# Last norms of an encoder layer begun on sums without the last two experts, whose rows are gathered and scattered in turn

## The chip, the cores and the metric

The kernel runs on one core of one Trainium2 chip. Times are device microseconds of one execution; an engine's name is written PE (TensorE), DVE (VectorE), ACT (ScalarE), POOL (GpSimd) and SP (SyncE, which here only issues transfers).

## What is computed

One encoder layer over two sequences of 512 tokens with 1024 features: two kinds of attention, a gated merge, a layer norm, and then a mixture of 16 experts of which each token uses two, followed by the last layer norm. Only the end matters here:

```python
x = layer_norm(ALPHA * x + merged @ w_out, ln1_g, ln1_b)
y = jnp.zeros((b * s, d), F32)
for e in range(N_EXPERTS):
    a, u = jnp.split(t @ w_ei[e], 2, axis=-1)
    y = y + gate[:, e:e + 1] * ((jax.nn.silu(a) * u) @ w_eo[e]).astype(F32)
return layer_norm(ALPHA * x + moe, ln2_g, ln2_b)
```

## The kernel before

Tokens are sorted by expert into slots of 256 rows, and the experts run two by two (`pair`, b = 0 and 1; z = 2 pair + b numbers them, 0 to 15). Weights come in six chunks of 128x2048 f32 per expert, loaded by SP into four buffers `moe_raw`; ACT copies each into a high half (`moe_hi`), DVE, or POOL for chunk 2 (`POOL_C`), subtracts to get the low half (`moe_lo`), and PE makes three matmuls of every product of halves. POOL gathers each expert's rows (`x_rows`), PE turns them, and the result goes, weighted by the gate, into `y_sb[b]`, from where POOL scatters it with an accumulating transfer into `token_sums` in HBM (`expert_dmas`, L651 to L683). The semaphores `y_out[b]` tell that such scatters have landed.

Each expert has two halves of its hidden width. For a half, ACT computes the silu and DVE the gated product `h_full` (`gated_half`), PE turns it by four transposes (L1043), ACT and DVE split the turned activations into high and low (`acts_hi`, `acts_lo`, tile `hT`), and PE multiplies with the chunks 4 and 5. PE's own order in an expert is: chunks 0 to 2, transposes of the first half (they wait for its `h_full`), chunk 3, a part of chunk 4, transposes of the second half, the rest.

The last expert (z = 15) is not scattered. The core works like this at the end, and nothing reorders it: each engine takes its instructions in the written order, and semaphores join them.

- SP (L543 to L554) loads the norm's gain and offset (`ln2p`, shown as `ln_params`), waits until the last scatter into buffer 0 (z = 14) has landed, and loads the sums of all 1024 tokens as eight tiles of 128x1024 (`sum_tile`, in `moe_raw`), 512 KB each. When DVE has finished a tile it is written to the output.
- POOL (L692 to L727): it waits for the same landing. A tiny addition (`bear`, `wait_bearer`) bears each such set of waits. Then it gathers from `token_sums` the rows that the last expert has (`last_rows`, two transfers in `x_rows[0]`), computes the ten reciprocal roots of the variances (`rstd`, two small instructions each, in the order of `ROOTS`), and scatters the two finished row tiles over the output, after all eight sum tiles have been written there.
- ACT (`measure`, L1371 to L1385) gets a tile's mean and squared deviation: two passes over the tile and a small copy. Tile 0 is measured by DVE (`statistics`).
- DVE (L1893 to L1936) normalises (`normalize`, two instructions of 128x1024, the first waiting for the root), and adds the last expert's result from PSUM to the gathered rows (`add_last`) before they are measured.

A token of the last expert is so normalised twice: once with an incomplete sum, once right, and the second row overwrites the first.

## Time and profile before

| | us |
|---|---|
| median of 3 runs (lowest, highest) | 1349.81 (1349.29, 1351.34) |
| the profiled execution, its own time | 1348.48 |
| its span, first to last instruction | 1346.8 |
| PE busy | 1259.4 (94%) |
| DVE, ACT, POOL busy | 700.6, 621.4, 352.9 |

The profile is one execution. Busy shares are means over the whole span. What the end of the kernel is worth is read from the order of time there: a row of the timeline gives start and length of an instruction (or of several merged ones), and in brackets how long its engine had been idle before it and what ended that.

### The profile page before, as it was taken

The numbers are of one execution on the slowest core, as the hardware profiler recorded it, in microseconds if no ns is written. First come the engines' busy times: TensorE is split into PE (matmuls) and PEld (weight loads), VectorE is DVE, ScalarE is ACT, GpSimd is POOL, SyncE is SP. The second block draws the span as 40 slices with busy tenths as digits, with TensorE's granted clock in tenths as the row PEclk, the third lists the DMA queues.
The fourth block names the chain that finished last, engine by engine and source line by source line (L and its number), as shares of the span: only waits on it lengthen the run. The fifth ranks groups of instructions, "written<-read, shape, count | busy, mean of one in ns | idle before, by whom it ended". The sixth has DMA issues, their size and how long they took to land.

```text
span 1346.8 us, 19106 instructions
## 1 busy us (share of the span) xinstructions
PE 1259.4 (94%) x7182; PEld 1031.7 (77%) x7183; DVE 700.6 (52%) x890; ACT 621.4 (46%) x844; POOL 352.9 (26%) x306
## 2 busy tenths in 40 slices
PE   5999899999999999999999999589999999989992
PEld 4888867788878888956788878567788788878871
DVE  4233367322476333266522365768755765776456
ACT  4222476432233322276532231667754665775445
POOL 0532000000120332000000020148743746585333
PEclk9999999999999999999999999589999999999996
DMA  6742200023363322200012544469977978898553
GB/s 218 255 145 94 94 1 2 1 94 123 128 235 113 122 94 94 95 32 1 1 63 85 187 151 171 129 226 312 339 263 211 299 230 295 262 354 274 178 180 153
DMA packets 63521, 212.33 MB, mean 158 GB/s; under 512 B 12390, under 2 KB 12902, under 8 KB 62647
## 3 DMA queue, kind: packets, MB, share of 16 engines
q1 hardware_dynamic: 49052, 178.24, 38.4%
q0 software_dynamic: 11808, 24.59, 7.1%
q10 hardware_dynamic: 2592, 8.53, 1.6%
q8 instruction: 50, 0.82, 0.2%
q14 instruction: 19, 0.16, 0.0%
HBM read 199.00 MB, written 34.25 MB: 173 GB/s over the span
## 4 chain that ended last, share of the span: by engine, by line
PE 83%; DVE 7%; ACT 4%; issue 3%; POOL 1%; DMA 1%; ACTq 0%; SPq 0%; DVEq 0%; POOLq 0%
PE banks L736 22%; PE banks L738 22%; PE banks L737 22%; PE banks L902 2%; PE banks L866 2%; PE banks L937 2%; DVE moe_lo L1444 2%; PE banks L1019 2%; PE banks L944 2%; PE banks L877 1%; POOL gated L606 1%; PE banks L770 1%; PE banks L1043 1%; DVE h_full L1842 1%; PE banks L1005 1%
## 5 line engine op out<-in xcount | busy, mean ns | idle before, releaser
L1463 DVE TENSOR_TENSOR wlo<-raw,whi 128x2048 fp32r<-128x2048 f32 (+1 forms) x52 | 116.0, 2231 | 184.3 <-ACT whi L1135 184.3
L1292 ACT ACTIVATE moe_hi<-moe_raw 128x2048 fp32r<-128x2048 f32 x96 | 183.7, 1918 | 48.1 <-PE banks L738 31.9
L1444 DVE TENSOR_TENSOR moe_lo<-moe_raw,moe_hi 128x2048 fp32r<-128x2048 f32 x81 | 183.7, 2290 | 19.5 <-ACT moe_hi L1292 19.4
L736 PE MATMUL banks<-xT,whi 128*128 128x512 f32 x448 | 175.9, 393 | 0.0
L737 PE MATMUL banks<-xT,whi 128*128 128x512 f32 x448 | 175.3, 391 | 0.0
L738 PE MATMUL banks<-xT,wlo 128*128 128x512 f32 x448 | 175.3, 391 | 0.0
L606 POOL TENSOR_TENSOR gated<-gated,kqv 128x512 f32<-128x512 f32 x16 | 25.3, 1598 | 496.7 <-DVE kqv L1605 496.7
L736 PE MATMUL banks<-moe_lo,xeh 128*128 128x512 f32 x368 | 146.6, 398 | 5.4 <-DVE moe_lo L1444 2.3
L736 PE MATMUL banks<-wlo,xT 128*128 128x256 f32 (+1 forms) x448 | 135.4, 302 | 13.0 <-DVE wlo L1463 13.0
L738 PE MATMUL banks<-moe_hi,xel 128*128 128x512 f32 x368 | 144.9, 394 | 0.0
L737 PE MATMUL banks<-moe_hi,xeh 128*128 128x512 f32 x368 | 144.7, 393 | 0.0
L1135 ACT ACTIVATE whi<-raw 128x2048 fp32r<-128x2048 f32 (+1 forms) x52 | 95.9, 1845 | 97.5 <-PE banks L738 89.8
L738 PE MATMUL banks<-whi,xT 128*128 128x256 f32 (+1 forms) x448 | 134.6, 300 | 0.0
L737 PE MATMUL banks<-whi,xT 128*128 128x256 f32 (+1 forms) x448 | 134.5, 300 | 0.0
L736 PEld LDWEIGHTS banks<-xT,whi 128*128 128x128 f32 x448 | 84.8, 189 | 18.3 <-issue 0.9
L736 PEld LDWEIGHTS banks<-wlo,xT 128*128 128x128 f32 x448 | 86.8, 194 | 15.3 <-issue 12.6
L738 PEld LDWEIGHTS banks<-xT,wlo 128*128 128x128 f32 x448 | 84.7, 189 | 17.8
L737 PEld LDWEIGHTS banks<-xT,whi 128*128 128x128 f32 x448 | 84.8, 189 | 17.5
L737 PEld LDWEIGHTS banks<-whi,xT 128*128 128x128 f32 x448 | 86.8, 194 | 2.6
L738 PEld LDWEIGHTS banks<-whi,xT 128*128 128x128 f32 x448 | 86.7, 193 | 2.6
L736 PEld LDWEIGHTS banks<-moe_lo,xeh 128*128 128x128 f32 x368 | 70.0, 190 | 21.5 <-issue 4.4
L664 POOL TENSOR_TENSOR moe_lo<-moe_raw,moe_hi 128x2048 fp32r<-128x2048 f32 x15 | 69.3, 4617 | 48.8 <-ACT moe_hi L1292 48.6
(273 smaller groups left out, 2321.5 us busy)
## 6 DMA issues: line engine op xcount, KB each, us to landing
moe_raw<-in_expert_w SPq DMA_DIRECT2D x192, 512.0 KB
raw<-in_front_w SPq DMA_DIRECT2D x104, 512.0 KB, 4.9
toeplitz_rows<-bias_rows POOLq DMA_DIRECT2D x4, 1152.0 KB, 13.0
kqv<-in_x_turned SPq DMA_DIRECT2D x8, 512.0 KB, 7.6
pt<-in_x SPq DMA_DIRECT2D x2, 2048.0 KB, 10.2
x_rows<-pt ACTq DMA_DIRECT2D x8, 512.0 KB, 2.7
token_sums<-pt ACTq DMA_DIRECT2D x8, 512.0 KB, 3.7
moe_raw<-token_sums SPq DMA_DIRECT2D x8, 512.0 KB, 8.7
```

The lines of the kernel that those rows point to most:

```text
L606: nc.gpsimd.tensor_tensor(gated[:, n, :], gated[:, n, :], sg[:, n, :], ALU.add).then_inc(summed, 1)
L664: nc.gpsimd.tensor_tensor(moe_lo[m % SPLIT_E], moe_raw[m % RAW_E], moe_hi[m % SPLIT_E].bitcast(F32), ALU.subtract).then_inc(e_lo_pool, 1)
L736: mm(dst, left[0], right[1], start=first, stop=False)
L737: mm(dst, left[0], right[0], start=False, stop=False)
L738: return mm(dst, left[1], right[0], start=False, stop=last)
L866: last = mm(bank[score_bank(p, v)][:, :], qA[halves[v], m, t * P:(t + 1) * P], kA[halves[v], :], start=True, stop=True)
L902: last = nc.tensor.transpose(bank[v][:, j * P:(j + 1) * P], src[:, j * P:(j + 1) * P], ident)
L937: last = mm(dst[v], vA[:, j, v, :], turned[p % 2][v][0][:, j * P:(j + 1) * P], start=(j == 0), stop=(j == 3))
L1135: A(view(w_slot(c)[0], shape), view(raw[c % 2], shape), ACT.Copy).then_inc(w_hi, 1)
L1292: A(moe_hi[m % SPLIT_E], moe_raw[m % RAW_E], ACT.Copy).then_inc(e_hi, 1)
L1444: V.tensor_tensor(moe_lo[m % SPLIT_E], moe_raw[m % RAW_E], moe_hi[m % SPLIT_E].bitcast(F32), ALU.subtract).then_inc(lo_sem(m % ECH), 1)
L1463: V.tensor_tensor(view(lo, shape), view(raw[c % 2], shape), view(hi, shape).bitcast(F32), ALU.subtract).then_inc(w_split, 1)
```

## The change

The sums are read earlier: SP waits only for the scatters into buffer 1 (z = 13) and loads the eight tiles as buffers come free: two into `y_sb[1]`, the others into `moe_raw` 0 to 2 behind the low halves that read them. They lack the last two experts. The scatter of z = 14 waits for all eight loads, so that it changes nothing that is being read. The rows of z = 14 (`prev`) are gathered after that scatter beside those of z = 15 (`last`), all four tiles are measured and normalised, and the output gets first the eight sum tiles, then the rows of `prev`, then, when these have landed, those of `last`. There are twelve tiles to norm in place of ten, and four gathers and four output scatters in place of two and two. DVE and ACT take norms and measurements between the steps of the last expert, in another order than before.

```diff
-MEASURED_BY_ACT = [1, 2, 3, 4, 5, LAST, 6, 7, LAST + 1]
+MEASURED_BY_ACT = [1, 2, 3, 4, 5, 6, 7, LAST, LAST + 1, LAST + 2, LAST + 3]
...
-        sum_tile = [moe_raw[j // 2][:, (j % 2) * D:(j % 2 + 1) * D] for j in range(NT)]
+        sum_tile = [(y_sb[1], moe_raw[0], moe_raw[1], moe_raw[2])[j // 2][:, (j % 2) * D:(j % 2 + 1) * D] for j in range(NT)]
...
-        fin_mv, fin_scale, fin_neg = [place(n, 2 * (NT + 2)) for n in ("fin_mv", "fin_scale", "fin_neg")]
-        out_ids, out_part_ids = place("out_ids", 2, I32), place("out_part_ids", 6, I32)
+        fin_mv, fin_scale, fin_neg = [place(n, 2 * (NT + 4)) for n in ("fin_mv", "fin_scale", "fin_neg")]
+        out_ids, out_part_ids = place("out_ids", 4, I32), place("out_part_ids", 12, I32)
...
-        last_rows = [x_rows[0][:, c * D:(c + 1) * D] for c in range(2)]
+        last_rows = [x_rows[1 - b][:, c * D:(c + 1) * D] for b in range(2) for c in range(2)]
...
             last = last_pair * 2 + 1
-            for a in range(2):
-                c = (ECH - 1, POOL_C)[a]
-                sp.wait_ge(lo_sem(c), lo_by(last, c))
-                sp.dma_start(ln2p[:, a * D:(a + 1) * D], (ln2_g, ln2_b)[a][0].partition_broadcast(P)).then_inc(ln2_in, 16)
-            sp.wait_ge(y_out[0], passes * (NE // 2) * 32)
+            sp.wait_ge(y_out[1], last_pair * 32 + 32)
             for j in range(NT):
+                if j == 2:
+                    sp.wait_ge(lo_sem(POOL_C), lo_by(last, POOL_C))
+                elif j in (4, 6):
+                    sp.wait_ge(lo_sem(j // 2 + 1), lo_by(last, j // 2 + 1))
                 sp.dma_start(sum_tile[j], acc_d[j * P:(j + 1) * P, :]).then_inc(sum_in[j], 16)
+                if j == 1:
+                    sp.wait_ge(e_used, last * ECH - ECH + SPLIT_E + XCH)
+                    for a in range(2):
+                        sp.dma_start(ln2p[:, a * D:(a + 1) * D], (ln2_g, ln2_b)[a][0].partition_broadcast(P)).then_inc(ln2_in, 16)
             for j in range(NT):
                 sp.wait_ge(f_last, j + 1)
                 sp.dma_start(out_v[j // TT, :, j % TT], sum_tile[j]).then_inc(f_out, 16)
...
+                if sums:
+                    for j in range(NT):
+                        pool.wait_ge(sum_in[j], 16)
                 bear(2).then_inc(bearer_ready, 1)
                 for c in range(2):
...
             pair = last_pair
-            expert_dmas(pair, 0, False)
+            expert_dmas(pair, 0, False, True)
...
             pool.wait_ge(y_out[1], pair * 32 + 32)
             pool.wait_ge(rows_in[0], pair * 32 + 32)
             pool.wait_ge(scatter_ids_in[1], pair * 16 + 16)
+            pool.wait_ge(rows_T, pair * 8 + 16)
             bear(1).then_inc(last_ready, 1)
             pool.wait_ge(last_ready, 1)
-            for c in range(2):
+            for c, signal in ((0, prev_in), (1, prev_in), (2, last_in), (3, last_in)):
                 nc.gpsimd.indirect_dma_start(
                     out=last_rows[c], out_offset=None, in_=acc_d[:, :],
-                    in_offset=bass.IndirectOffsetOnAxis(ap=scatter_ids[1][:, SLOT_W * c:SLOT_W * c + 1], axis=0),
-                    bounds_check=MAXTOK - 1, oob_is_err=False).then_inc(last_in, 16)
+                    in_offset=bass.IndirectOffsetOnAxis(ap=scatter_ids[c // 2][:, SLOT_W * (c % 2):SLOT_W * (c % 2) + 1], axis=0),
+                    bounds_check=MAXTOK - 1, oob_is_err=False).then_inc(signal, 16)
...
             pool.wait_ge(eps_ready, 1)
             for j in ROOTS:
                 rstd(j)
-            pool.wait_ge(ids_turned, 1)
+            pool.wait_ge(ids_turned, 2)
             pool.wait_ge(f_out, 16 * NT)
-            for c in range(2):
-                pool.wait_ge(last_normed, c + 1)
+            for c, ready, n, signal in ((0, prev_normed, 1, prev_out), (1, prev_normed, 2, prev_out),
+                                        (2, last_normed, 1, last_out), (3, last_normed, 2, last_out)):
+                pool.wait_ge(ready, n)
+                if c == 2:
+                    pool.wait_ge(prev_out, 32)
                 nc.gpsimd.indirect_dma_start(
                     out=out.rearrange("s n d -> (s n) d"), out_offset=bass.IndirectOffsetOnAxis(ap=out_ids[:, c:c + 1], axis=0),
-                    in_=last_rows[c], in_offset=None, bounds_check=MAXTOK - 1, oob_is_err=False).then_inc(last_out, 16)
+                    in_=last_rows[c], in_offset=None, bounds_check=MAXTOK - 1, oob_is_err=False).then_inc(signal, 16)
             pool.wait_ge(last_out, 32)
...
                 total, square = fin_mv[:, 2 * j + 1:2 * j + 2], fin_scale[:, j:j + 1]
                 if j < NT:
                     act.wait_ge(sum_in[j], 16)
+                elif j < NT + 2:
+                    act.wait_ge(prev_in, 32)
                 else:
-                    act.wait_ge(last_added, 2 * (j - NT) + 2)
+                    act.wait_ge(last_added, 2 * (j - NT) - 2)
                 if n > 0:
                     act.wait_ge(f_square, n)
                 A(fin_scratch, tile, ACT.Copy, accum_out=total).then_inc(f_sum, 1)
...
                 A(fin_scratch, tile, ACT.Square, bias=fin_neg[:, j:j + 1], accum_out=square).then_inc(f_square, 1)
             z = last_pair * 2 + 1
+            measure(1)
+            measure(2)
             gated_half(z, 0)
+            measure(3)
             acts_hi(z, 0)
-            measure(1)
+            measure(4)
             gated_half(z, 1)
-            measure(2)
+            measure(5)
             acts_hi(z, 1)
-            for j in MEASURED_BY_ACT[2:]:
+            for j in MEASURED_BY_ACT[5:]:
                 measure(j)
...
                 chain(V.scalar_tensor_tensor(tile, tile, fin_neg[:, j:j + 1], ln2p[:, 0:D], ALU.add, ALU.mult))
                 V.scalar_tensor_tensor(tile, tile, fin_scale[:, j:j + 1], ln2p[:, D:2 * D], ALU.mult, ALU.add).then_inc(signal, 1)
-            dve.wait_ge(scatter_ids_in[1], pair * 16 + 16)
-            ids = scatter_ids[1].rearrange("p (c a) -> p c a", a=SLOT_W)[:, :, 0]
-            parts = [out_part_ids[:, 2 * i:2 * i + 2] for i in range(3)]
-            V.tensor_scalar(parts[0], ids, 3 * SEQ, None, ALU.bitwise_and)
-            V.tensor_scalar(parts[1], ids, P - 1, 2, ALU.bitwise_and, ALU.logical_shift_left)
-            chain(V.tensor_scalar(parts[2], ids, 7, TT - 1, ALU.logical_shift_right, ALU.bitwise_and))
-            chain(V.tensor_tensor(parts[0], parts[0], parts[1], ALU.bitwise_or))
-            V.tensor_tensor(out_ids, parts[0], parts[2], ALU.bitwise_or).then_inc(ids_turned, 1)
-
-            gated_half(z, 0)
-            acts_lo(z, 0)
             dve.wait_ge(sum_in[0], 16)
             statistics(0)
+            dve.wait_ge(scatter_ids_in[1], pair * 16 + 16)
+            for b in range(2):
+                ids = scatter_ids[b].rearrange("p (c a) -> p c a", a=SLOT_W)[:, :, 0]
+                parts = [out_part_ids[:, 6 * b + 2 * i:6 * b + 2 * i + 2] for i in range(3)]
+                V.tensor_scalar(parts[0], ids, 3 * SEQ, None, ALU.bitwise_and)
+                V.tensor_scalar(parts[1], ids, P - 1, 2, ALU.bitwise_and, ALU.logical_shift_left)
+                chain(V.tensor_scalar(parts[2], ids, 7, TT - 1, ALU.logical_shift_right, ALU.bitwise_and))
+                chain(V.tensor_tensor(parts[0], parts[0], parts[1], ALU.bitwise_or))
+                V.tensor_tensor(out_ids[:, 2 * b:2 * b + 2], parts[0], parts[2], ALU.bitwise_or).then_inc(ids_turned, 1)
+
+            def add_last(c):
+
+                dve.wait_ge(y_last, c + 1)
+                rows = last_rows[2 + c]
+                for d in range(2):
+                    col = slice(d * 512, (d + 1) * 512)
+                    V.scalar_tensor_tensor(rows[:, col], bank[4 + 2 * c + d][:, :], slot_gate(1, c), rows[:, col],
+                                           ALU.mult, ALU.add).then_inc(last_added, 1)
+
             dve.wait_ge(ln2_in, 32)
             normalize(0, f_last)
+            gated_half(z, 0)
+            normalize(1, f_last)
+            normalize(2, f_last)
+            acts_lo(z, 0)
+            normalize(3, f_last)
+            normalize(4, f_last)
             gated_half(z, 1)
-            normalize(1, f_last)
+            normalize(5, f_last)
             acts_lo(z, 1)
-
-            def add_last(c):
-
-                dve.wait_ge(y_last, c + 1)
-                for d in range(2):
-                    col = slice(d * 512, (d + 1) * 512)
-                    V.scalar_tensor_tensor(last_rows[c][:, col], bank[4 + 2 * c + d][:, :], slot_gate(1, c), last_rows[c][:, col],
-                                           ALU.mult, ALU.add).then_inc(last_added, 1)
-
-            normalize(2, f_last)
-            normalize(3, f_last)
+            normalize(6, f_last)
+            normalize(7, f_last)
             dve.wait_ge(last_in, 32)
             add_last(0)
-            normalize(4, f_last)
-            normalize(5, f_last)
+            normalize(NT, prev_normed)
             add_last(1)
-            normalize(6, f_last)
-            normalize(7, f_last)
+            normalize(NT + 1, prev_normed)
             for c in range(2):
-                normalize(NT + c, last_normed)
+                normalize(NT + 2 + c, last_normed)
 R_MEMBER = 4 * NE
```

On POOL, from the bearer ahead of the scatter of z = 14 to the first roots, before (`y_sb_116` is `y_sb[0]`, `x_rows_109` and `x_rows_110` are `x_rows[0]` and `x_rows[1]`, a row with ALU work on `fin_scale` is half a root):

```order
L649 TENSOR_TENSOR wait_bearer<-wait_bearer 128x1 [waits scatter_ids_in0,y_dve,y_act]
L679 DMA token_sums<-y_sb_116,slot_ids 1024x1024 x2
L692 ISA
L649 TENSOR_TENSOR wait_bearer<-wait_bearer 128x1 [waits rows_in0,y_out1,scatter_ids_in1,y_out0,bearer_ready]
L700 DMA x_rows_109<-token_sums,slot_ids 128x1024 [waits last_ready]
L700 DMA x_rows_109<-token_sums,slot_ids 128x1024
L710 ISA
L710 TENSOR_SCALAR fin_scale<-fin_mv 128x1 [waits f_var,eps_ready]
L715 TENSOR_TENSOR fin_scale<-fin_scale,small 128x1 [waits f_scaled]
```

and now:

```order
L654 TENSOR_TENSOR wait_bearer<-wait_bearer 128x1 [waits sum_in3,sum_in2,sum_in4,sum_in1,sum_in5,sum_in0,sum_in6,scatter_ids_in0,sum_in7,y_dve,y_act]
L687 DMA token_sums<-y_sb_116,slot_ids 1024x1024 x2
L700 ISA
L705 ISA [waits rows_in0,y_out1,scatter_ids_in1,y_out0,bearer_ready]
L654 TENSOR_TENSOR wait_bearer<-wait_bearer 128x1 [waits rows_T]
L709 DMA x_rows_110<-token_sums,slot_ids 128x1024 [waits last_ready]
L709 DMA x_rows_110<-token_sums,slot_ids 128x1024
L709 DMA x_rows_109<-token_sums,slot_ids 128x1024 x2
L719 ISA
L719 TENSOR_SCALAR fin_scale<-fin_mv 128x1 [waits f_var,eps_ready]
L724 TENSOR_TENSOR fin_scale<-fin_scale,small 128x1 [waits f_scaled]
```

The bearer has eight waits more and two gathers stand more ahead of the roots; the roots stand behind the wait for `y_out0` in both.

On DVE, from the first gated product of the last expert to the second, before (L1842 is `h_full`, L1848 the low half of the turned activations, L1896 and L1897 one norm):

```order
L1842 TENSOR_TENSOR h_full<-silu,banks 128x512 [waits silu_done]
L1848 TENSOR_TENSOR hT_115<-banks,hT_96 128x512 [waits h_hi]
L1887 BN_STATS fin_stats<-moe_raw_89 128x6 [waits sum_in0]
L1887 BN_STATS fin_stats<-moe_raw_89 128x6
L1889 BN_AGGR fin_mv<-fin_stats 128x2 [waits f_step]
L1891 TENSOR_SCALAR fin_neg<-fin_mv 128x1 [waits f_var]
L1896 SCALAR_TENSOR_TENSOR moe_raw_89<-moe_raw_89,fin_neg,ln_params 128x1024 [waits f_root,ln2_in,f_step]
L1897 SCALAR_TENSOR_TENSOR moe_raw_89<-moe_raw_89,fin_scale,ln_params 128x1024 [waits f_step]
L1840 REGISTER_ALU
L1842 TENSOR_TENSOR h_full<-silu,banks 128x512 [waits silu_done,h_turned]
```

and now, from the first norm on, which follows the statistics of tile 0 and the turned ids (L1859 is `h_full`, L1865 the low half of activations, L1913 and L1914 one norm):

```order
L1913 SCALAR_TENSOR_TENSOR y_sb_117<-y_sb_117,fin_neg,ln_params 128x1024 [waits f_root,ln2_in]
L1914 SCALAR_TENSOR_TENSOR y_sb_117<-y_sb_117,fin_scale,ln_params 128x1024 [waits f_step]
L1857 ISA
L1858 REGISTER_ALU [waits h_turned]
L1859 TENSOR_TENSOR h_full<-silu,banks 128x512 [waits silu_done]
L1913 SCALAR_TENSOR_TENSOR y_sb_117<-y_sb_117,fin_neg,ln_params 128x1024 [waits f_root]
L1914 SCALAR_TENSOR_TENSOR y_sb_117<-y_sb_117,fin_scale,ln_params 128x1024 [waits f_step]
L1913 SCALAR_TENSOR_TENSOR moe_raw_89<-moe_raw_89,fin_neg,ln_params 128x1024 [waits f_root]
L1914 SCALAR_TENSOR_TENSOR moe_raw_89<-moe_raw_89,fin_scale,ln_params 128x1024 [waits f_step]
L1865 TENSOR_TENSOR hT_115<-banks,hT_96 128x512 [waits h_hi]
L1913 SCALAR_TENSOR_TENSOR moe_raw_89<-moe_raw_89,fin_neg,ln_params 128x1024 [waits f_root]
L1914 SCALAR_TENSOR_TENSOR moe_raw_89<-moe_raw_89,fin_scale,ln_params 128x1024 [waits f_step]
```

The first norm, with its wait for a root (`f_root`), now stands ahead of the first product; behind it come two norms, the low half, two more norms (of which the first one is shown from its start), and then the second product.

## Rows read from the trace of the kernel before

**Rows 1.** The page's part 4, the chain that ended last, by engine

```profile
PE 83%; DVE 7%; ACT 4%; issue 3%; POOL 1%; DMA 1%; ACTq 0%; SPq 0%; DVEq 0%; POOLq 0%
```

**Rows 2.** Windows: span of time, its length, each engine's busy us (instructions), clock, DMA, GB/s

```profile
1280.00:1300.00 20.00, 20.00 (x90) 16.50 (x89) 9.14 (x11) 5.59 (x5) 4.45 (x3) 1.00 0.33 81
...
1320.00:1347.00 27.00, 1.97 (x9) 1.28 (x7) 17.11 (x16) 10.39 (x21) 9.07 (x12) 0.60 0.30 119
```

**Rows 3.** Timeline of POOL: start us, us, engine, line, operation, [idle before <-releaser]

```profile
1253.51 3.67 POOL L679 DMA_INDIRECT token_sums<-y_sb,slot_ids  x1 [1.54 <-issue]
...
1287.72 0.18 POOL L649 TENSOR_TENSOR wait_bearer<-wait_bearer 128x1 f32<-128x1 f32 x1 [11.93 <-ACT y_sb L1363]
...
1288.41 1.61 POOL L679 DMA_INDIRECT token_sums<-y_sb,slot_ids  x1 [0.51 <-issue]
...
1300.59 0.19 POOL L649 TENSOR_TENSOR wait_bearer<-wait_bearer 128x1 f32<-128x1 f32 x1 [7.61 <-issue]
...
1301.59 1.08 POOL L700 DMA_INDIRECT x_rows<-token_sums,slot_ids  x1 [0.81 <-POOL wait_bearer L649]
...
1302.97 1.03 POOL L700 DMA_INDIRECT x_rows<-token_sums,slot_ids  x1 [0.30 <-issue]
...
1305.98 0.25 POOL L710 TENSOR_SCALAR fin_scale<-fin_mv 128x1 f32<-128x1 f32 x1 [1.98 <-DVE fin_mv L1889]
...
1338.90 0.98 POOL L724 DMA_INDIRECT out_dram<-x_rows,out_ids  x1 [1.17 <-DVE x_rows L1897]
```

**Rows 4.** Timeline of DVE, same columns, in the last two experts and behind

```profile
1282.52 2.29 DVE L1444 TENSOR_TENSOR moe_lo<-moe_raw,moe_hi 128x2048 fp32r<-128x2048 f32 x1 [0.60 <-ACT moe_hi L1292]
...
1289.25 2.29 DVE L1444 TENSOR_TENSOR moe_lo<-moe_raw,moe_hi 128x2048 fp32r<-128x2048 f32 x1 [1.68 <-ACT moe_hi L1292]
...
1297.57 0.69 DVE L1842 TENSOR_TENSOR h_full<-silu,banks 128x512 f32<-128x512 f32 x1 [5.41 <-ACT silu L1339]
...
1307.03 1.29 DVE L1896 SCALAR_TENSOR_TENSOR moe_raw<-moe_raw,fin_neg,ln_params 128x1024 f32<-128x1024 f32 x1 [1.05 <-POOL fin_scale L715]
...
1309.56 0.68 DVE L1842 TENSOR_TENSOR h_full<-silu,banks 128x512 f32<-128x512 f32 x1
...
1336.79 1.28 DVE L1897 SCALAR_TENSOR_TENSOR x_rows<-x_rows,fin_scale,ln_params 128x1024 f32<-128x1024 f32 x1
```

**Rows 5.** Timeline of PE, same columns, in the last expert

```profile
1302.19 0.60 PE L1043 MATMUL banks<-ident,h_full 128*128 128x128 f32 x4
...
1310.29 0.66 PE L1043 MATMUL banks<-ident,h_full 128*128 128x128 f32 x4 [0.64 <-DVE h_full L1842]
...
1313.41 0.50 PE L736 MATMUL banks<-moe_lo,hT 128*128 128x512 f32 x1 [1.08 <-DVE hT L1848]
...
1321.57 0.40 PE L738 MATMUL banks<-moe_hi,hT 128*128 128x512 f32 x1
```

**Rows 6.** Windows, columns as in rows 2, for what the DMA engines moved

```profile
1239.40:1244.10 4.70, 4.70 (x28) 3.95 (x27) 2.19 (x4) 3.37 (x4) 1.14 (x3) 1.00 0.69 222
...
1290.00:1296.60 6.60, 6.60 (x31) 5.47 (x30) 2.09 (x6) 0.00 (x0) 2.68 (x2) 1.00 0.93 222
...
1297.00:1300.40 3.40, 3.40 (x17) 2.82 (x16) 0.69 (x1) 0.54 (x1) 0.00 (x0) 1.00 0.09 30
```

**Rows 7.** Timeline of ACT: the starts of two measurements, one behind the other

```profile
1314.59 1.06 ACT L1381 ACTIVATE fin_scratch<-moe_raw 128x1024 f32<-128x1024 f32 x1
...
1317.34 1.06 ACT L1381 ACTIVATE fin_scratch<-moe_raw 128x1024 f32<-128x1024 f32 x1
```

**Rows 8.** Windows, columns as in rows 2, for PE's matmuls and its clock

```profile
885.00:888.00 3.00, 3.00 (x8) 2.32 (x8) 0.00 (x0) 0.00 (x0) 0.00 (x0) 0.50 0.70 249
...
889.00:892.00 3.00, 3.00 (x15) 2.49 (x14) 0.00 (x0) 1.92 (x1) 2.02 (x2) 1.00 0.32 74
...
1325.00:1326.00 1.00, 0.00 (x0) 0.00 (x0) 1.00 (x2) 1.00 (x2) 1.00 (x1) 0.58 0.37 148
```

**Rows 9.** L724, POOL's scatters of finished rows into the output: issue to landing

```profile
DMA to landing us min/median/max: 2.6/3.0/3.5
```

7 lines of the change are left out of this document (4 added, 3 removed).

## The prediction

> **What bounds the kernel now.** I read the chain of waits first: 83% of it is TensorE (PE), and only its last stretch belongs to other engines [rows 1]. The windows say where that stretch begins: PE is busy 20.00 of 20 us up to 1300, and 1.97 in the 27 us from 1320 on [rows 2]. So the diff can pay in two places: PE's few stalls before its last matmul, which starts at 1321.57 and ends at 1321.97, and the 24.8 us behind it in which VectorE (DVE), ScalarE (ACT) and GpSimd (POOL) finish the norms. Everything up to about 1268 is the same code on every engine. The reader is to see in the engines' own order of time what each is doing while the last expert runs: POOL waits from the scatter of the expert before it (1288.41) to 1300.59 and then gathers [rows 3], DVE has its first product ready long before PE needs it (1297.57 against 1302.19) [rows 4, 5], and only from 1304 on does anybody touch the norms.
>
> **What is moved early, and what hides it.** Six of the eight sum tiles go to buffers that the low halves of the last expert's weights still read. The last two loads follow the low half that starts at 1282.52 and takes 2.29 us, so they are issued at 1284.8 [rows 4]. A pair of 512 KB weight loads fills the window 1239.4 to 1244.1 (222 GB/s times 4.7 us is 1.04 MB), issue and landing together [rows 6]: tile 7 lands at about 1289.5. The DMA engines are only 0.33 busy from 1280 to 1300 [rows 2], so the loads cost nobody anything. ACT measures two tiles ahead of its silu (2.75 us each, the pitch of two measurements [rows 7]); it is busy 5.59 of the 20 us there [rows 2], so 5.5 more cost nothing. DVE's statistics, turned ids and later its norms cost only what they stand in front of.
>
> **POOL's new wait, and the order behind it.** The scatter of the last-but-one expert now waits for all eight loads: its bearer instruction goes from 1287.72 to about 1289.6, **+1.9 us**. Behind it stands what stood there before: wait until that scatter has landed, a bearer, the gathers, and only then the roots. From bearer to bearer it took 1300.59 - 1287.72 = 12.9 us [rows 3]; I carry that over: 1302.5. It could be 2 us more (a scatter issued beside a low half on DVE took 3.67 us, this one 1.61, and the new one begins beside the low half of 1289.25) or 2 us less (the loads of the norm's parameters, which ran beside it, are gone from there) [rows 3, 4]. Then four gathers in place of two: the first 1.0 us after the bearer, each next 1.38 later, the last 1.08 long: POOL is free at 1302.5 + 1.0 + 4.1 + 1.1 = 1308.7 instead of 1304.0.
>
> **Who is behind that on DVE.** Before, DVE computed the gated product of the last expert (h_full) and then its first norm. Now the norm of tile 0 stands ahead of h_full and needs POOL's first root. From the start of that root to the start of the norm it took 1307.03 - 1305.98 = 1.05 us, from there to the next product 1309.56 - 1307.03 = 2.53 [rows 3, 4], from that to PE's transposes 1310.29 - 1309.56 = 0.73 [rows 5]. So: 1308.7 + 0.1 + 1.05 + 2.53 + 0.73 = 1313.1. PE wanted to make these transposes at 1302.19, and has nothing else that it may do. **+10.9 us**, the large term. It contains the 1.9 of above.
>
> **The clock.** After PE's last matmul the granted clock fell in the window 1325 to 1326 (0.58), that is, from 2.4 to 1.2 GHz, 3 to 4 us after work stopped. Elsewhere, behind another pause, PE ran 8 matmuls in the 3 us from 885 at 0.50 and 15 in the 3 us from 889 at 1.00 [rows 8]. A stall of 11 us falls into this; some 3.5 us of resumed work at half speed lose half of themselves: **+1.75**. The lower end is 0, if the clock held.
>
> **The second product and the rest of PE.** Between the two products DVE used to have one norm, a low half of activations and some statistics. Now it has four norms and the low half: 0.6 + 4 x 2.6 + 0.7 = 11.7 us, so the second product starts at 1312.4 + 11.7 = 1324.1 and its transposes at 1324.8. Without waiting PE would be there 1310.29 - 0.64 - 1302.19 = 7.5 us after the first ones [rows 5], plus 1.75: 1322.3. A stall of 2.5 in place of 0.64, **+1.9**. Next, the last norm ahead of the activations' low half waits for its measurement (silu when PE's last chunk has ended, six matmuls of 0.23 before 1322.3, so 1320.9 and 0.5 for itself; 2.75; a root 1.05: 1325.3), then 2.6 and 0.7: 3.9 us from transposes to matmuls instead of 1313.41 - 1310.29 = 3.1 [rows 5]: **+0.8**. A second fall of the clock costs 0 to 1.7; I take **+0.9**. PE ends 10.9 + 1.75 + 1.9 + 0.8 + 0.9 = 16.2 us later, at 1338.2.
>
> **The tail.** Behind PE's end DVE has the second addition (1.4), three norms of gathered rows (2.6 each) and, before the addition, the rest of what PE's lateness let it do. By the measurements (2.75 each, chained on ACT) norm 7 ends at 1334.8, the first addition at 1336.9, norm 8 at 1339.5, the second addition at 1340.9. The last measurement ends at 1343.7, its root at 1344.8; DVE itself ends at 1348.7, 10.5 us behind PE instead of 1338.07 - 1321.97 = 16.1 [rows 4, 5]. That is the gain of the change, 5.6 us. But POOL now writes in two rounds: first scatter 0.83 behind the root (as 1338.90 stood behind 1338.07), 1345.6; second 1347.0; landed 3.0 us later [rows 3, 9], at 1350.0; the last expert's at 1350.8 and 1352.2. So 3.5 us pass from DVE's end to the last issue in place of 0.8: 2.7 are given back. From the last issue to the end of the span it is 1346.8 - 1338.9 = 7.9: **1360.1**.
>
> **The sum.** 16.2 - 5.6 + 2.7 = +13.3 us on a span of 1346.8. The profiled execution's own time is 1348.48, 1.7 above its span, which gives 1361.8; it was itself 1.3 below the median of the three runs shown, 1349.81. Measured against that median: **1363.1 us**, 1.0% slower.
>
> **Rivals.** (a) *The scatter lands much sooner when alone.* For: from 1297 to 1300.4 the DMA engines are 0.09 busy, and from 1290 to 1296.6 they are 0.93 busy, partly with the norm's 1 MB of parameters, which at that window's 222 GB/s is 4.7 us [rows 6]. Against: the wait ended 3.4 us after traffic had nearly stopped, so not all of it is bytes. If all 4.7 us go, every step from the first root on moves with them: +8.6, 1358.4. The Trainium skill (DMA: Bandwidth & Descriptors, on the anatomy of one DMA) fits a DMA issued from GpSimd with 2.0 us plus its bytes at 436 GB/s. As an estimate 1 MB would have landed 4.4 us after the issue at 1288.41; the trace shows 12.2 us to the next bearer, and against that the sum goes by the trace. By the rule the sum would be about +5.5, still slower.
> (b) *The other side: faster.* If POOL came to the first root by about 1294, norms 0 to 3 (10.4 us) would fit where DVE idles (busy 9.14 of the 20 us to 1300 [rows 2], 5.41 in a piece before its product [rows 4]), PE would lose even its old stalls of 0.64 and 1.08 and end at 1320.2; 14.0 us to the last issue as above and 7.9 more give 1342.1, -4.7: 1345.1. It decides at 1294, but the scatter alone is issued at 1288.4 and POOL stands behind its landing.
> (c) *No change.* The root comes just in time for h_full (by about 1299), but four norms between the products still hold PE 2 to 3 us twice, and the two rounds of writes eat the tail's gain: about +1, 1351. It needs POOL free 9 us sooner than I have it.
> (d) *More than I count.* POOL's small operations and scatters beside a busy DVE took up to twice their shortest time, the clock falls at both stalls, the second round of writes waits longer: +18 to +21, 1368 to 1371.
>
> **Numbers.** Forecast 0.77, (a) 0.09, (b) 0.02, (c) 0.03, (d) 0.09. The forecast's own range by the bounds above (2 us either way for the landing, 0 to 0.8 more for the clock, 1.5 for the roots) is 1359.5 to 1367; with (a) and the beginning of (d) the range is 1358 to 1368.5. Faster by over 0.2% (2.7 us, about what a measurement of this kernel can tell from no change) 0.02, within it 0.03, slower 0.95.
>
> **What would show it.** In the profile of the changed kernel: POOL's bearer before the scatter near 1289.6 and the one before the gathers near 1302.5; the first norm on DVE at 1309.8 with a wait on POOL of 10 us or more and h_full behind it at 1312.4; PE's transposes idle about 11 us with h_full as the releaser; a granted clock of 0.50 for some 3.5 us behind; PE's end at 1338; two pairs of scatters into the output, 3 to 4 us apart. It is wrong if h_full is there before 1303, or if POOL's first root comes before the gathers' wait has ended.

## The result and the profile after

The changed kernel takes 1360.18 us (median of 4 runs, 1359.13 to 1363.37) against 1349.98 (4 runs, 1349.29 to 1351.34): a ratio of 1.0081, with a 95% interval of 1.0065 to 1.0097, so 0.8% slower. Its profiled execution took 1360.88 us, with a span of 1359.2 against 1346.8.

The page's chain of waits, which before gave PE 83% [rows 1], is followed back here through the last 4% only and says nothing on the bound. The windows do (columns as in rows 2):

```profile
1280.00:1300.00 20.00, 20.00 (x89) 16.49 (x89) 10.81 (x19) 12.88 (x19) 4.24 (x5) 1.00 0.56 169
1320.00:1335.60 15.60, 12.06 (x46) 9.23 (x46) 11.49 (x12) 13.33 (x27) 5.85 (x10) 0.89 0.34 135
1335.60:1359.20 23.60, 0.00 (x0) 0.00 (x0) 10.09 (x9) 3.99 (x8) 8.32 (x8) 0.57 0.12 48
```

PE is still full up to 1300, and the early loads (DMA 0.56 busy instead of 0.33 [rows 2]) cost it nothing. But it now works until 1335.6 rather than 1322, and 23.6 us of tail still follow. What PE waits for, from its timeline in the last expert (L1055 the transposes of `h_full`, L748 to L750 the three matmuls of a product; columns as in rows 3):

```profile
1309.34 1.12 PE L1055 MATMUL banks<-ident,h_full 128*128 128x128 f32 x4 [6.82 <-DVE h_full L1859]
...
1320.60 0.66 PE L1055 MATMUL banks<-ident,h_full 128*128 128x128 f32 x4 [1.05 <-DVE h_full L1859]
...
1325.56 0.79 PE L748 MATMUL banks<-moe_lo,hT 128*128 128x512 f32 x1 [2.91 <-DVE hT L1865]
...
1335.17 0.40 PE L750 MATMUL banks<-moe_hi,hT 128*128 128x512 f32 x1
```

The first transposes came at 1302.19 before, the second at 1310.29, and the last matmul at 1321.57 [rows 5]. DVE's timeline says whom PE waited for:

```profile
1289.43 2.29 DVE L1461 TENSOR_TENSOR moe_lo<-moe_raw,moe_hi 128x2048 fp32r<-128x2048 f32 x1 [1.68 <-ACT moe_hi L1304]
...
1306.08 1.28 DVE L1913 SCALAR_TENSOR_TENSOR y_sb<-y_sb,fin_neg,ln_params 128x1024 f32<-128x1024 f32 x1 [11.39 <-POOL fin_scale L724]
...
1308.60 0.68 DVE L1859 TENSOR_TENSOR h_full<-silu,banks 128x512 f32<-128x512 f32 x1
...
1319.86 0.68 DVE L1859 TENSOR_TENSOR h_full<-silu,banks 128x512 f32<-128x512 f32 x1
1322.30 1.28 DVE L1913 SCALAR_TENSOR_TENSOR moe_raw<-moe_raw,fin_neg,ln_params 128x1024 f32<-128x1024 f32 x1 [1.75 <-POOL fin_scale L724]
...
1344.96 1.28 DVE L1914 SCALAR_TENSOR_TENSOR x_rows<-x_rows,fin_scale,ln_params 128x1024 f32<-128x1024 f32 x1
```

The norm ahead of the first product waits 11.39 us for POOL, the product stands behind it, and another norm waits 1.75 us ahead of the last low half. POOL's timeline: the two bearers (L654), the scatter (L687), the gathers (L709), the first root, and at the end the writes (L736):

```profile
1291.01 0.77 POOL L654 TENSOR_TENSOR wait_bearer<-wait_bearer 128x1 f32<-128x1 f32 x1 [15.04 <-DMA moe_raw<-token_sums]
1291.94 1.61 POOL L687 DMA_INDIRECT token_sums<-y_sb,slot_ids  x1 [0.16 <-issue]
1293.85 1.56 POOL L687 DMA_INDIRECT token_sums<-y_sb,slot_ids  x1 [0.30 <-issue]
1298.89 0.19 POOL L654 TENSOR_TENSOR wait_bearer<-wait_bearer 128x1 f32<-128x1 f32 x1 [3.48 <-issue]
1299.89 1.09 POOL L709 DMA_INDIRECT x_rows<-token_sums,slot_ids  x1 [0.81 <-POOL wait_bearer L654]
...
1303.91 0.99 POOL L709 DMA_INDIRECT x_rows<-token_sums,slot_ids  x1 [0.30 <-issue]
1305.05 0.25 POOL L719 TENSOR_SCALAR fin_scale<-fin_mv 128x1 f32<-128x1 f32 x1 [0.15 <-issue]
...
1343.78 2.11 POOL L736 DMA_INDIRECT out_dram<-x_rows,out_ids  x1 [0.18 <-issue]
1346.20 0.98 POOL L736 DMA_INDIRECT out_dram<-x_rows,out_ids  x1 [0.30 <-issue]
1349.48 0.96 POOL L736 DMA_INDIRECT out_dram<-x_rows,out_ids  x1 [2.31 <-DMA out_dram<-x_rows,out_ids]
1350.75 0.96 POOL L736 DMA_INDIRECT out_dram<-x_rows,out_ids  x1 [0.30 <-issue]
```

From bearer to bearer it is now 7.9 us instead of 12.9 [rows 3], and 4.5 us pass from DVE's end (1346.24) to the last issue instead of 0.8. Last, PE's clock, in the column behind the five engines:

```profile
1304.00:1305.00 1.00, 0.00 (x0) 0.00 (x0) 0.00 (x0) 0.00 (x0) 0.90 (x1) 0.95 0.66 86
1305.00:1306.00 1.00, 0.00 (x0) 0.00 (x0) 0.00 (x0) 0.00 (x0) 0.83 (x2) 0.50 0.88 356
1314.00:1315.00 1.00, 1.00 (x4) 0.71 (x3) 1.00 (x3) 0.00 (x0) 0.91 (x2) 0.50 0.00 0
1315.00:1316.00 1.00, 1.00 (x6) 0.83 (x5) 1.00 (x1) 0.00 (x0) 0.00 (x0) 0.93 0.88 352
...
1326.00:1327.00 1.00, 1.00 (x3) 0.71 (x3) 0.96 (x2) 1.00 (x1) 0.00 (x0) 0.50 1.01 410
1328.00:1329.00 1.00, 1.00 (x5) 0.76 (x4) 0.28 (x2) 0.94 (x4) 0.83 (x2) 0.61 0.00 0
1329.00:1330.00 1.00, 1.00 (x6) 0.83 (x5) 1.00 (x1) 0.94 (x2) 0.00 (x0) 1.00 0.95 385
```

It fell to 1.2 GHz inside the first stall and stayed there for 5.7 us of resumed work, and again for some 3 us behind the third stall.

**Where the 12.4 us of span came from.** PE's end moved by 13.6: 7.15 of first stall, 2.75 of clock behind it and 0.4 of second stall (in truth one term of 3.15, as e5_ln_beside shows below), 1.85 between the second transposes and their matmuls (4.96 instead of 3.12), and 1.45 of clock behind that. DVE ends 10.7 us behind PE's end instead of 16.1, -5.4. DVE's end to the last issue is +3.7, and the last issue to the end of the span 8.45 instead of 7.9, +0.55. 13.6 - 5.4 + 3.7 + 0.55 = 12.4.

### The profile page after: what moved, and what is told of

The parts are those of the page before. It is cut to its first block and busy times, and to the rows that moved or that the text cites. A ratio compares the mean times of both kernels' runs of the same rounds, so it can differ in the third digit from the quotient of the medians.

```text
span 1359.2 us, 19148 instructions
## 1 busy us (share of the span) xinstructions
PE 1263.9 (93%) x7182; PEld 1035.0 (76%) x7183; DVE 705.9 (52%) x899; ACT 626.1 (46%) x854; POOL 360.1 (26%) x314
## 5 line engine op out<-in xcount | busy, mean ns | idle before, releaser
L748 PE MATMUL banks<-xT,whi 128*128 128x512 f32 x448 | 175.9, 393 | 0.0
L750 PE MATMUL banks<-xT,wlo 128*128 128x512 f32 x448 | 175.3, 391 | 0.0
L748 PE MATMUL banks<-moe_lo,xeh 128*128 128x512 f32 x368 | 147.8, 402 | 4.9 <-DVE moe_lo L1461 2.3
L748 PE MATMUL banks<-wlo,xT 128*128 128x256 f32 (+1 forms) x448 | 135.4, 302 | 13.3 <-DVE wlo L1480 13.3
L750 PE MATMUL banks<-moe_hi,xel 128*128 128x512 f32 x368 | 145.6, 396 | 0.0
L750 PE MATMUL banks<-whi,xT 128*128 128x256 f32 (+1 forms) x448 | 134.6, 300 | 0.0
L748 PEld LDWEIGHTS banks<-xT,whi 128*128 128x128 f32 x448 | 84.8, 189 | 18.4 <-issue 0.9
L748 PEld LDWEIGHTS banks<-wlo,xT 128*128 128x128 f32 x448 | 86.8, 194 | 15.5 <-issue 12.9
L750 PEld LDWEIGHTS banks<-xT,wlo 128*128 128x128 f32 x448 | 84.7, 189 | 17.8
L750 PEld LDWEIGHTS banks<-whi,xT 128*128 128x128 f32 x448 | 86.7, 193 | 2.5
L748 PEld LDWEIGHTS banks<-moe_lo,xeh 128*128 128x128 f32 x368 | 70.5, 192 | 21.2 <-issue 4.1
L748 PE MATMUL banks<-moe_lo,hT 128*128 128x512 f32 x184 | 76.6, 416 | 6.3 <-DVE hT L1865 6.3
```

The lines of the kernel that those rows point to most:

```text
L748: mm(dst, left[0], right[1], start=first, stop=False)
L750: return mm(dst, left[1], right[0], start=False, stop=last)
```

## Experiments

All stamps of a profile can lie some us earlier or later from one execution to the next: DVE's last low half starts at 1286.45 in one and at 1293.60 in another, and all that the edits touch on PE and DVE lies around or behind it. So the table counts from that start in the profiled execution of each kernel, and gives the timed runs beside it. A ratio is to the kernel before as timed together with that run, whose median lay between 1349.09 and 1350.57 us. The differences of the last column agree with what the ratios give within 1.7 us.

| kernel | runs, median us | ratio to before (95%) | PE's end | DVE's end | span's end |
|---|---|---|---|---|---|
| before | 4, 1349.98 | | 32.7 | 48.8 | 57.6 |
| changed | 4, 1360.18 | 1.0081 (1.0065 to 1.0097) | 46.1 | 56.8 | 69.8 |
| e1_order | 6, 1357.86 | 1.0052 (1.0033 to 1.0071) | 32.2 | 51.9 | 64.9 |
| e2_roots | 5, 1355.39 | 1.0039 (1.0024 to 1.0054) | 38.6 | 50.5 | 63.4 |
| e3_ln_early | 10, 1349.66 | 0.9992 (0.9982 to 1.0001) | 32.5 | 48.6 | 57.4 |
| e4_no_prev_out | 4, 1356.04 | 1.0043 (1.0027 to 1.0060) | 44.0 | 55.1 | 64.0 |
| e5_ln_beside | 4, 1362.68 | 1.0098 (1.0081 to 1.0115) | 46.3 | 58.0 | 71.0 |
| e6_norm_early | 12, 1345.50 | 0.9973 (0.9961 to 0.9984) | 32.2 | 45.5 | 54.3 |
| e7_no_stall | 10, 1351.36 | 1.0015 (1.0006 to 1.0024) | 32.2 | 46.9 | 59.9 |
| e8_product_first | 4, 1361.28 | 1.0082 (1.0065 to 1.0099) | 42.5 | 55.1 | 68.1 |
| e9_order_only | 10, 1349.32 | 0.9996 (0.9984 to 1.0009) | 35.4 | 48.7 | 57.5 |
| e10_ln_later | 4, 1365.23 | 1.0110 (1.0082 to 1.0138) | 46.5 | 57.8 | 70.8 |
| e11_roots_first | 4, 1358.09 | 1.0057 (1.0041 to 1.0074) | 40.7 | 52.8 | 65.7 |
| e12_prev_early | 12, 1348.95 | 0.9997 (0.9988 to 1.0006) | 32.2 | 47.7 | 56.7 |

The theory: PE pays for standing, by way of DVE, behind a root that stands behind the scatter's landing and the gathers; the tail pays for a second round of writes. The main rival: early sums are worth nothing, whatever the order.

### DVE's old order, and one swap alone

```diff
+            gated_half(z, 0)
+            acts_lo(z, 0)
             dve.wait_ge(ln2_in, 32)
             normalize(0, f_last)
-            gated_half(z, 0)
+            gated_half(z, 1)
             normalize(1, f_last)
-            normalize(2, f_last)
-            acts_lo(z, 0)
-            normalize(3, f_last)
-            normalize(4, f_last)
-            gated_half(z, 1)
-            normalize(5, f_last)
             acts_lo(z, 1)
...
+            for j in range(2, NT):
+                normalize(j, f_last)
```

> The changed kernel, with DVE alone put back into the old order around the last expert: product, low half, norm 0, product, norm 1, low half, then norms 2 to 7. My theory (the first norm, waiting for POOL's root, stands ahead of the product that PE needs): PE makes the first transposes at 1302 to 1303 without a stall, no fall of the clock, PE ends at 1322 to 1323, and the span is 1352 to 1354, 5 to 7 us less than the changed kernel's 1359.2, but still 6 above the kernel before, for two norms more on DVE and two rounds of writes. Rival (early loads, the eight waits or four gathers slow the end by themselves): PE still ends above 1328 and the span stays at 1357 or more.

As the theory had it, PE's transposes wait for nothing and the clock holds; PE ends where it did in the kernel before. The table gains 4.9 us on the changed kernel, where 5 to 7 were expected. What is left, 7.3 us in the table, is twelve norms that start behind the same late root (3.1 us at DVE's end) and 4.3 us of writes. The second run swaps only the first two steps:

```diff
+            gated_half(z, 0)
             dve.wait_ge(ln2_in, 32)
             normalize(0, f_last)
-            gated_half(z, 0)
```

> The changed kernel with one pair of steps swapped on DVE: the first gated product stands ahead of norm 0 again, all else as changed. Theory (the root's lateness is what is paid, not that one product's place): PE's first transposes lose their 7.2 us of stall, but norms 0 to 2, which begin at about 1306 as before, now stand ahead of the low half that PE wants by about 1308 and gets at 1314.5; a stall of 5 to 6 us there, another of 2 to 4 at the second product, the clock falls once or twice; PE's end 10 to 12 us behind the kernel before instead of 13.6, the time 1357 to 1360. Rival (the one product is the whole loss): the time falls by the stall and its clock, 10 us, to 1349 to 1351.

The stall moves on to the low half behind the same norms. PE's timeline:

```profile
1318.31 0.77 PE L748 MATMUL banks<-moe_lo,hT 128*128 128x512 f32 x1 [6.13 <-DVE hT L1865]
...
1323.85 0.48 PE L1055 MATMUL banks<-ident,h_full 128*128 128x128 f32 x1 [2.64 <-DVE h_full L1859]
```

The span's end gains 1.7 us in the table, and in the timed runs nothing (1361.28 us, above the 1357 to 1360 expected). So the loss is not the one product's place, but the late root in front of everything PE needs.

### Roots ahead of the landing, roots ahead of the gathers

First, three roots go ahead of POOL's wait for the scatter (the edit shown; the definition of `rstd` moves up with them). In the second run they stand behind that wait but ahead of the four gathers:

```diff
+            for j in ROOTS[:3]:
+                rstd(j)
             pool.wait_ge(bearer_ready, pair * 4 + 3)
             pool.wait_ge(y_out[0], pair * 32 + 32)
...
-            for j in ROOTS:
+            for j in ROOTS[3:]:
```

> The changed kernel, with POOL's roots of tiles 0, 1 and 2 ahead of its wait for the scatter's landing; nothing else moves. My theory (what holds DVE is that POOL stands in that wait): first root at about 1295.6, norm 0 behind it, product at about 1299, first transposes at 1302.2, no fall of the clock. Four norms between the products still cost PE 1 to 3 us at the second transposes and the low half, so PE ends at 1322 to 1326, and the span is 1346 to 1350, that is, within 3 us of the kernel before. Rival (the order on DVE costs as much by itself): span at 1353 or more.

> The changed kernel with POOL's first three roots behind the landing of the scatter, as changed, but ahead of the four gathers. It parts the gathers' share of the first stall from the landing's. Theory (5.2 us of the 7.2 are the gathers, 2 the landing and the norm itself): the first root one us behind the bearer, PE's first stall 2 to 2.5 us; the gathers then run beside norms, stretched to 1.5 to 2 us each, the root of tile 3 comes about 1312, and the second product waits 5 to 7 us behind norms 3 and 4; PE's end 11 to 13 us behind that of the kernel before, the time 1357.5 to 1360. Rival (a first stall under 3 us doesn't drop the clock, and the rest is hidden): 1352 to 1354.

The first expectation missed: the first stall goes, but the second product takes its place (PE's timeline of e2_roots):

```profile
1316.00 0.48 PE L1057 MATMUL banks<-ident,h_full 128*128 128x128 f32 x1 [5.71 <-DVE h_full L1861]
```

In e11_roots_first the first stall is 0.94 us, against 6.82: with the gathers behind, 5.9 of it is gone (5.2 expected), and the landing costs no more than one us. Its rival had a short first stall too, but the rest hidden; PE then waits 6.90 for the second product. The reason is the same in both; POOL's timeline of e11_roots_first:

```profile
1306.94 1.94 POOL L724 DMA_INDIRECT x_rows<-token_sums,slot_ids  x1 [0.20 <-issue]
1309.19 2.06 POOL L724 DMA_INDIRECT x_rows<-token_sums,slot_ids  x1 [0.30 <-issue]
1311.56 1.00 POOL L724 DMA_INDIRECT x_rows<-token_sums,slot_ids  x1 [0.30 <-issue]
```

A gather beside a norm takes 2 us instead of 1; the four hold up root 3 until 1313.92, and with it norms 3 and 4 and the product behind them. The Trainium skill (SBUF — State Buffer, "Who interferes with whom") says that an instruction of VectorE with two SBUF inputs contends with an instruction of GpSimd that reads SBUF, because its second input comes through a shared read interface. The rows agree as far as they go: a norm's instruction has two such inputs and is 1.28 us long, and the two gathers beside norms took some 1 us more. That it is this port which the issue waits for is not shown by any run.

### The product ahead of norm 3, and earlier writes

e2_roots, with one more move:

```diff
             acts_lo(z, 0)
-            normalize(3, f_last)
-            normalize(4, f_last)
             gated_half(z, 1)
-            normalize(5, f_last)
+            normalize(3, f_last)
             acts_lo(z, 1)
+            normalize(4, f_last)
+            normalize(5, f_last)
```

> The changed kernel with the first three roots ahead of the wait for the scatter (as in the run before with that), and besides with the second gated product ahead of norm 3 instead of behind norm 4. Theory (what the change costs in PE's stalls comes from products queued behind roots; without them what is left is twelve norms on DVE and two rounds of writes): PE's stalls fall under 1.5 us in sum and the clock stays up, PE's last matmul ends near where it does in the kernel before, DVE's last norm 1 to 2 us later than there, 4.5 us from it to the last issue: 1351 to 1353.5, still above the kernel before. Rival (the early sums do pay once nothing stalls): under 1349.3.

PE waits for nothing but 1.07 us for the last low half, as before, and the time (1351.36) is in the range expected. The table parts gain from loss. DVE's last norm, the twelfth, ends 2.0 us sooner than the tenth of the kernel before, where I had expected it 1 to 2 us later, and from there to the end it takes 13.0 us instead of 8.7. So the early sums do pay, 2.0 us, and the second round of writes takes 4.3. That this round is the rest is shown by leaving it out of the changed kernel, and by issuing it sooner in e7_no_stall:

> The changed kernel without the two scatters of the last-but-one expert's rows into the output (those rows stay as the sum tiles left them), everything ahead of them unchanged. If the second round of writes costs what lies between the last norm and the last issue (4.5 us against 0.8 before): last issue at about 1347.1, span 1355 to 1355.5, 3.7 to 4.2 us less. Rival (the last root and the norms set the end anyway): less than 1 us.

```diff
-            for j in ROOTS[3:]:
+            for j in ROOTS[3:NT + 2]:
                 rstd(j)
...
+                if c in (1, 2):
+                    rstd(NT + c + 1)
                 pool.wait_ge(ready, n)
```

> The changed kernel as in the run e7_no_stall, and besides POOL scatters the two row tiles of the last-but-one expert over the output as soon as they are normed, the first ahead of the root of tile 10 and the second ahead of the root of tile 11, where it was idle 3.3 and 3.0 us. In e7_no_stall DVE's last norm already ended 2 us sooner, counted from the same low half, than in the kernel before, and the second round of writes took 4.2 us behind it. Theory (that round is what eats the gain): DVE's end 0 to 1.3 us later than in e7_no_stall (the last root waits for one issue), the last issue 0.8 to 1.2 behind it instead of 4.5, so 2 to 4 us gained: 1347.5 to 1349.5, ratio to the kernel before 0.998 to 1.0; still not as fast as e6_norm_early (0.9973). Rival (the eight tiles are not in the output soon enough, or the issues hold up the roots and with them DVE): 1350.5 to 1352, no gain over e7_no_stall.

Without it (the rows of `prev` then keep the values of the sum tiles), DVE's end to span's end is 8.9 us instead of 13.0, 4.1 less, as expected. The whole row of the table is 5.8 below the changed kernel: here the third stall was 2.20 us and the clock held behind it, so PE's end lies 2.2 us and DVE's 1.7 us earlier, ahead of anything that the edit touches. With the round issued between the last roots, POOL waits 1.00 us for its landing instead of 2.30:

```profile
1337.85 1.24 POOL L740 DMA_INDIRECT out_dram<-x_rows,out_ids  x1 [1.00 <-DMA out_dram<-x_rows,out_ids]
1340.29 0.96 POOL L740 DMA_INDIRECT out_dram<-x_rows,out_ids  x1 [1.21 <-DVE x_rows L1918]
```

The last issue is 0.8 behind DVE's end (1339.48) again, DVE itself 0.8 later. 1348.95 us, in the range expected, is no difference to the kernel before: in its best order here, the idea breaks even.

### What makes the scatter land late

The norm's parameters loaded early in the kernel before; beside the scatter in the changed kernel; and there once more, 3.5 us behind the bearer:

```diff
+            sp.wait_ge(e_used, last * ECH - ECH + SPLIT_E + XCH)
             for a in range(2):
-                c = (ECH - 1, POOL_C)[a]
-                sp.wait_ge(lo_sem(c), lo_by(last, c))
+                if a == 1:
+                    sp.wait_ge(lo_sem(POOL_C), lo_by(last, POOL_C))
                 sp.dma_start(ln2p[:, a * D:(a + 1) * D], ...).then_inc(ln2_in, 16)
...
+                if j == 6:
+                    sp.wait_ge(lo_sem(ECH - 1), lo_by(last, ECH - 1))
                 sp.dma_start(sum_tile[j], acc_d[j * P:(j + 1) * P, :]).then_inc(sum_in[j], 16)
```

> The kernel before, with the norm's gain and offset loaded some 15 us earlier (offset and gain at 1273 to 1275 in place of 1291.6), so that they don't run beside the scatter of the last expert but one. If those loads delayed the landing (in the changed kernel 7.9 us from bearer to bearer against 12.9): the wait ends 8 to 9 us behind the bearer, at 1296, the sums are read 4 us earlier and the span is 1342 to 1344. If the scatter takes its 12.9 us for another reason (DVE's low half beside the second issue, which took 2.66 us against 1.56): the wait ends at 1299 to 1300.6 and the span stays within 1.5 us of 1346.8.

```diff
-                if j == 1:
-                    sp.wait_ge(e_used, last * ECH - ECH + SPLIT_E + XCH)
+                if j == NT - 1:
+                    sp.wait_ge(bearer_ready, last_pair * 4 + 3)
```

> The changed kernel with one thing put back: the norm's gain and offset (1 MB) are loaded once the scatter of the last-but-one expert has been issued, as the kernel before did, and no longer among the eight sum tiles. Theory (the loads beside the scatter are what made it 12.9 us from bearer to bearer in the kernel before, and their absence is the 5 us by which the prediction of the first root was late): bearer to bearer goes from 7.9 back to 12 to 13 us, PE's first stall from 7 to about 11.5 us, and the time to 1363.5 to 1365.5, near the 1363.1 predicted. Rival (the landing is shorter because the sum tiles are read before it and not behind it, or because the scatter starts at another moment): bearer to bearer stays under 9 us and the time within 0.7 of the changed kernel's 1360.2.

(In e10_ln_later the wait is for `ids_turned` in place of `bearer_ready`.)

> The changed kernel with the norm's gain and offset loaded some 3.5 us after the scatter's bearer (behind the turned ids on DVE), which is where they stood against it in the kernel before (bearer 1287.72, loads about 1291.6). In the run that put them 0.9 us after the bearer, bearer to bearer was 10.9 us, not 12.9. Theory (what counts is how much of their 1 MB lies beside the scatter's own packets, and these start about 2 us after the bearer): bearer to bearer 12.5 to 13.5 us, PE's first stall about 12 us, the time 1364 to 1366. Rival (the missing 2 us have another cause, the two scatters' place or the other loads ahead of them): bearer to bearer stays at 11 or below, and the time at 1362 to 1363.

Bearer to bearer, without the parameters beside it: 7.9 (changed), 7.6 to 7.9 (e1_order, e4_no_prev_out, e8_product_first, e11_roots_first), 7.5 (e3_ln_early), 8.4 (e6_norm_early, below); in e2_roots, e7_no_stall and e12_prev_early three roots stand between the two bearers, so that they don't tell. With them: 12.9 (before), 12.6 (e9_order_only, below), 10.9 (e5_ln_beside), 10.5 (e10_ln_later). The windows show why: in both kernels the bearer comes 1 to 2 us behind the end of nearly all traffic, and with the parameters there is more traffic. First the changed kernel, then the one before:

```profile
1291.00:1294.00 3.00, 3.00 (x15) 2.46 (x14) 2.83 (x10) 2.84 (x6) 2.52 (x3) 1.00 0.00 0
1294.00:1297.50 3.50, 3.50 (x17) 2.92 (x16) 0.62 (x6) 1.07 (x3) 1.42 (x1) 1.00 1.00 153
1297.50:1300.00 2.50, 2.50 (x13) 2.07 (x12) 0.00 (x0) 2.44 (x5) 0.30 (x2) 1.00 0.04 5
```

```profile
1290.00:1293.00 3.00, 3.00 (x15) 2.49 (x14) 2.09 (x6) 0.00 (x0) 2.68 (x2) 1.00 0.87 122
1293.00:1296.00 3.00, 3.00 (x15) 2.49 (x14) 0.00 (x0) 0.00 (x0) 0.00 (x0) 1.00 1.01 309
1296.00:1299.00 3.00, 3.00 (x14) 2.47 (x14) 0.69 (x1) 0.60 (x1) 0.00 (x0) 1.00 0.31 101
```

Alone, the scatter's packets take 3.5 us; with the parameters, about 8. Taking the parameters away in the kernel before took 5.4 us off (e3_ln_early), and 4.5 in e6_norm_early. Putting them back in the changed kernel brought only 2.6 to 3 us. That missed: 12 us and more were expected of both runs. The time of e5_ln_beside, 1362.68, fell short of its range too. That of e10_ln_later came out in its first theory's range, but its landing by the rival's, and the table has it level with e5_ln_beside. The other 2 us are not settled: in the kernel before the second issue took 2.66 us beside a low half on DVE, and 1.56 here, but it took 2.66 in e3_ln_early too, with a landing of 7.5. Whether the two together do it was not tried.

In e3_ln_early the landing came 5 us sooner and the time did not move (0.9992). POOL's timeline there says who is late next:

```profile
1298.81 0.19 POOL L652 TENSOR_TENSOR wait_bearer<-wait_bearer 128x1 f32<-128x1 f32 x1 [2.26 <-issue]
...
1309.34 0.25 POOL L713 TENSOR_SCALAR fin_scale<-fin_mv 128x1 f32<-128x1 f32 x1 [7.12 <-DVE fin_mv L1892]
```

The root waits for DVE's statistics, which are written behind the low half of the activations. My expectation for the landing held, and that for the time (a gain) missed.

### A version that is faster

The kernel before with the early parameters, and with statistics and norm 0 written in the gap that DVE has ahead of that low half, every later norm moving one place forward (ACT measures tile 1 ahead of the high half, and the later tiles one place sooner). The second run has the same order without the early parameters:

```diff
             gated_half(z, 0)
-            acts_lo(z, 0)
             dve.wait_ge(sum_in[0], 16)
             statistics(0)
             dve.wait_ge(ln2_in, 32)
             normalize(0, f_last)
+            acts_lo(z, 0)
+            normalize(1, f_last)
             gated_half(z, 1)
-            normalize(1, f_last)
+            normalize(2, f_last)
             acts_lo(z, 1)
...
```

> The kernel before (ten norms, sums with all but the last expert) with the norm's parameters loaded early, as in the run that did only this, and in addition DVE's statistics and norm of tile 0 and ACT's measurement of tile 1 put ahead of the low and high halves of the first activations, every later norm one place forward. Theory (landing 5 us earlier was worth nothing there because nobody used it; DVE idles 5.2 us between the first product and the low half, and the second half of the tail is DVE's own work): norm 0 runs in that gap, DVE's last norm ends 3 to 4 us earlier, PE's stalls stay under 2 us together, and the time is 1345.5 to 1347.5 against 1350. Rival (the low half is then late and PE waits, or ACT's silu is held by a measurement): PE's end moves 2 us or more, and the time is 1349 to 1352.

> The kernel before with the order of the run e6_norm_early on DVE and ACT, but the norm's parameters loaded where they were, beside the scatter. Theory: the sum tile 0 is there only about 1304, norm 0 runs from about 1307 and the low half stands behind it; chunk 4 needs that half only behind chunk 3 (about 1308), so PE waits about 2 us there and 2 to 3 for the second product behind a measurement on ACT; DVE's end stays within 1 us: 1349.5 to 1351.5. Rival (the order alone is what pays, the landing is nothing): as fast as e6_norm_early within 0.7.

DVE's timeline in e6_norm_early:

```profile
1300.05 1.29 DVE L1891 BATCH_NORM_STATS2 fin_stats<-moe_raw 128x6 f32<-128x512 f32 x2 [1.59 <-DMA moe_raw<-token_sums]
...
1302.82 1.28 DVE L1900 SCALAR_TENSOR_TENSOR moe_raw<-moe_raw,fin_neg,ln_params 128x1024 f32<-128x1024 f32 x1 [1.05 <-POOL fin_scale L718]
...
1305.34 0.68 DVE L1852 TENSOR_TENSOR hT<-banks,hT 128x512 fp32r<-128x512 f32 x1
```

PE does not wait for the later low half, since chunk 3 stands ahead of its use. 1345.50 us is at the lower end of what was expected, 0.27% under the kernel before and 1.1% under the changed one. Each of the two edits alone shows no gain (0.9992, 0.9996, and 1 lies in both intervals; e9_order_only stalls PE by 4.1 us in three places and makes it up in the tail), together they are worth 3.3 us in the table: the early landing needs a reader, and the early reader needs the data.

## Why the prediction was right, and where its terms were off

Predicted: 1363.1 us, 1358 to 1368.5, slower. Measured: 1360.18, inside the range, and slower by the mechanism named: PE standing behind a root that stands behind the landing and four gathers, and a second round of writes. Of the 2.9 us between them, 0.9 lies in the sum (a span of 1360.1 against 1359.2) and 2.0 in the step from one profiled execution to a median: I added 1.3 for the execution before, and that of the changed kernel lay 0.7 above its own median. That the sum is so near is luck, because errors cancelled. The first stall came out 3.75 us short (7.15 against 10.9), and clock and second stall together 0.5 short; the low half brought 1.05 more than I had, the second fall of the clock 0.55, the tail 1.75.

- **"+1.9 us", POOL's wait for eight loads.** The bearer came at 1291.01 instead of 1289.6: **+3.3**. SP issued the last load by 1286.0, not at 1284.8, and its bytes moved until about 1289.4.
- **"From bearer to bearer it took 12.9 us; I carry that over".** This is the step that failed: 7.9, 5 us too long. I had bounded it at 2 us less and priced the rest as rival (a) with 0.09; I had noted that the parameter loads were gone from beside the scatter, and taking them away in the kernel before took off 4.5 to 5.4 us. So rival (a)'s effect happened at its full size (5.0 against 4.7). Its 1358.4 is nearer to the measured time than my 1363.1, and the total stayed in between only because other terms rose. The estimate from the Trainium skill (DMA: Bandwidth & Descriptors, on the anatomy of one DMA) had 1 MB landing 4.4 us after the first issue. Measured, alone, it was 7.0 (1291.94 to 1298.89), for what the window shows as 0.54 MB (153 GB/s times 3.5 us); the measurement decides.
- **Four gathers, root, norm, product, transposes.** Predicted 10.6 us from the bearer to PE (1302.5 to 1313.1), measured 10.45. PE's first transposes so stood 7.15 us later than before instead of 10.9. That h_full releases them, behind the first norm, was as predicted.
- **The clock, "+1.75" and "+0.9".** It did fall twice, and cost 2.75 and 1.45: the low clock lasted 5.7 us of resumed work, where I had taken 3.5 from [rows 8]. Behind the long stalls of five other runs it lasted 3.0 (e5_ln_beside) to 4.7 us (e2_roots); what made the difference is not known.
- **The second product, "+1.9".** +0.4: 1.05 us of stall instead of 2.5. DVE's part between the products, 11.26 against the predicted 11.7, was right, but PE came later by the clock.
- **The last low half, "+0.8".** +1.85. The norm ahead of it waited 1.75 us for the root of tile 5, by the path described.
- **The tail.** DVE's end 10.7 behind PE's (10.5 predicted). The second round costs 3.7 instead of 2.7. The first issue came 2.5 us ahead of DVE's end, where I had 3.1. It took 2.11 us beside the last norm, so that the next came 2.4 behind it instead of 1.4. From the second issue to the third it took 3.3 us instead of 3.8, which gave 0.5 back.
- **Rival (b)** asked for a first root by 1294 and promised -4.7. e2_roots and e7_no_stall had it 6.1 us behind DVE's last low half, which is 1295.4 in the kernel before, so 1.4 us later than that. e7_no_stall came to +2.3 in the table (1.0015), since DVE's end moved by no more than 2.0; what held it is not taken apart. **Rival (c)**, stalls and a tail that eats its gain at about +1, is what e2_roots comes nearest to, with one stall of 5.7 and +5.9 in the table.

e5_ln_beside adds something that the sum did not have. Its first stall is 2.9 us longer than in the changed kernel, but PE's end only 0.15 later and the span's end 1.2:

```profile
1309.27 1.11 PE L1055 MATMUL banks<-ident,h_full 128*128 128x128 f32 x4 [9.73 <-DVE h_full L1859]
...
1320.53 0.66 PE L1055 MATMUL banks<-ident,h_full 128*128 128x128 f32 x4 [2.36 <-DVE h_full L1859]
...
1324.19 0.50 PE L748 MATMUL banks<-moe_lo,hT 128*128 128x512 f32 x1 [1.62 <-DVE hT L1865]
```

From the first transposes to the second it is 11.26 us here, in the changed kernel, in e4_no_prev_out and in e10_ln_later, though the low clock lasted 3.0, 5.7, 4.2 and 4.1 us of resumed work. DVE's four norms and low half set these 11.26 us, not the clock. So the first fall of the clock costs nothing up to the second transposes: what it takes, the stall there gives back, and the two are one term (predicted 3.65, measured 3.15).

It costs one step later. ACT's second silu waits for the end of PE's chunk 3, and behind it stand a measurement, its root and the norm ahead of the last low half. ACT's silu in the changed kernel, then silu and norm in e5_ln_beside:

```profile
1318.21 0.60 ACT L1351 ACTIVATE silu<-banks 128x512 f32<-128x512 f32 x1 [4.58 <-PE banks L750]
```

```profile
1316.84 0.60 ACT L1351 ACTIVATE silu<-banks 128x512 f32<-128x512 f32 x1 [3.27 <-PE banks L750]
...
1320.92 1.28 DVE L1913 SCALAR_TENSOR_TENSOR moe_raw<-moe_raw,fin_neg,ln_params 128x1024 f32<-128x1024 f32 x1 [0.45 <-POOL fin_scale L724]
```

Counted from DVE's first product (1308.60, and 1308.54 in e5_ln_beside), the silu starts after 9.6 and 8.3 us, and the norm waits 1.75 and 0.45 us. By these 1.3 us the third stall shrinks from 2.91 to 1.62. The matmul behind it takes 0.50 us, not 0.79: the clock held, which saves the 1.45 of the second fall. 2.9 - 1.3 - 1.45 = 0.15. So a longer first stall can cost next to nothing at PE's end, and a term of the sum can take part of another with it.

## What to carry to other kernels

Before work is put ahead of something PE needs, follow its own wait back to the end: here a norm brought a root, four gathers and a scatter's landing along, and swapping one step only moved the stall. Do not carry a transfer's duration over when the edit removes what ran beside it: count the bytes in the window and ask when the traffic would end. Here an early result was worth nothing until its reader was moved too, and a second round of dependent writes at the very end was paid in full until it was issued before the last norms.

## What the hardware showed that I had not expected

- The scatter that accumulates into HBM, some 0.54 MB in two issues, took 7.5 to 8.4 us from bearer to bearer by itself, and 10.5 to 12.9 beside 1 MB of parameter loads.
- Indirect issues and the small power operation on POOL took 1.0 and 0.55 us by themselves, and up to 2.1 and 1.6 us beside norms on DVE.
- PE's granted clock went to 1.2 GHz in stalls of 5.7 (e2_roots), 6.1 (e8_product_first), 6.8 (changed) and 9.7 us (e5_ln_beside), and at the one of 2.9 us in the changed kernel. It held at stalls of 2.4 us in e5_ln_beside and 2.2 us in e4_no_prev_out.
- The low clock behind such a stall lasted 3.0 to 5.7 us of resumed work, in kernels that differ little.
